# A decoder layer on eight cores: inputs loaded ahead, deeper rings, evacuations moved between engines

## The chip, the cores and the metric

The kernel runs on the eight cores of one Trainium2 chip. Each core has its own engines: TensorE (PE) for matrix products and transposes, VectorE (DVE), ScalarE (ACT), GpSimd (POOL), and the queue engine SyncE (SP). GpSimd and SyncE issue the DMAs here: GpSimd those that cast f32 in memory to bf16 on chip (inputs and weights), SyncE the ones that don't cast (tables, state, stores). All cores run the same program on other tokens and exchange nothing. The metric is the device time in microseconds of the slowest core; lower is better.

## The reference, cut to what matters

One layer of a hybrid decoder: a projection `w_in` feeds three branches (a gated MLP, retention, cross-attention), whose gated sum goes through `w_out`, a layer norm and a SwiGLU network. The change lies in the retention branch and in how its inputs come in:

```python
h = x @ p['w_in']
q = _rotary(h[..., OFF_RQ:OFF_RK].reshape(B, T, R_HEADS, R_QK_DIM), pos)
k = _rotary(h[..., OFF_RK:OFF_RV].reshape(B, T, R_HEADS, R_QK_DIM), pos) * (R_QK_DIM ** -0.5)
vr = h[..., OFF_RV:OFF_RG].reshape(B, T, R_HEADS, R_V_DIM)
o, s_fin = _retention(q, k, vr, ret_s0)
o = (_standardize(o) * p['ret_gn_g'].reshape(R_HEADS, R_V_DIM)).reshape(B, T, R_V_WIDTH)
yb = (jax.nn.silu(h[..., OFF_RG:OFF_MQ].astype(jnp.float32)) * o) @ p['w_proj_b']
...
def step(s, inp):                       # one chunk of 128 tokens
    scores = jnp.einsum('bihd,bjhd->bhij', qc, kc) * dmask[None]
    o = (jnp.einsum('bhij,bjhe->bihe', scores, vc)
         + jnp.einsum('bihd,bhde->bihe', qc, s) * q_decay[None, :, :, None])
    s_new = (s * chunk_decay[None, :, None, None]
             + jnp.einsum('bjhd,bjhe->bhde', kc * k_decay[None, :, :, None], vc))
```

D_MODEL is 2048, there are 8 retention heads with q and k of 128 and v of 256. `_standardize` subtracts the mean and divides by the square root of variance plus 1e-5.

## The kernel before

Each core owns half of a prompt, 1024 tokens (eight tiles of 128, `x_own`), and one tile of sample tokens (16 sequences of 8, `x_smp`), so NT = 9 own tiles. To know the retention state at the start of the second half it recomputes the first half's keys and values (`x_pre`, eight tiles; zeros on cores that own the first half).

The stages follow one another in program order:
- Prefix: the x_pre tiles are loaded by GpSimd (1 MB of f32 each, 512 KB on chip) into a ring of two buffers `xin`, and transposed by TensorE (`load_transpose`), sixteen 128x128 blocks a tile; ScalarE and VectorE each evacuate half a tile.
- B0: for each head and prefix tile, k and v are projected and the state `Tall` is updated. A head's weights come in two loads, k (128 columns) and v (256 columns), into a ring of two `wkv` buffers.
- Own tokens: the nine own tiles are loaded and transposed into `xT`, again through the ring `xin`.
- B: for each head, a pipeline over the nine tiles (`run_pipeline`), five stages one step apart: `b_s0` (project q, k, v in sixteen matmuls of 512 columns; scale; rotary), `b_s1` (transpose q and k), `b_s2` (scores and mask), `b_s3` (output, state update, group norm, gate), `b_s4` (transpose the result into `bT`; for the sample tile also the update of the sequences' own state `s0`). In one step TensorE so works on five tiles. At the step whose number is 3 modulo 9 stand, ahead of the rest, the gate projections of all nine tiles of the head (`b_pre`), and behind it the state update of the last head's sample tile, its store and the load of the next state. A head's weights come in four loads (q, k, v, g) into one of two buffers `wh`; the four write the same buffer and so wait for one another.
- Stages A, C, M, O and the feed-forward network follow, and are not touched.

The order on each engine is the order of the Python code. A small tracker (`Prog`) adds the waits: an instruction waits for the last writer of what it reads, and for the last readers of what it writes. DMAs of one engine are issued in order, so a DMA that waits holds up those behind it. On-chip memory is one `Arena` of 53200 words a partition, taken by first fit; when a region is dropped, what still reads or writes it is kept as `ghosts`, and a new tile on that space waits for all ghosts of the free region it comes from, merged neighbours included. `evac` copies out of PSUM and, when no engine is named, takes ScalarE and VectorE in turn. In B this turn gives VectorE the copy in `b_s1` and ScalarE the one in `b_s4` from the fifth step on.

The functions that the change touches, with the line numbers of the profile:

Of the kernel before, what the change touches and what calls it, by code (L numbers as in the profile page):

```python
# [217 lines left out]
class Arena:  # L218
# [14 lines left out]

    def drop(self, reg):
# [24 lines left out]
def build_program():  # L259
# [55 lines left out]
    with contextlib.ExitStack() as es:  # L315
# [60 lines left out]

        r_cs = A.take(48, "cst_s")
# [38 lines left out]
        for t in range(NPRE):  # L416
            load_transpose(x_pre[t * 128:(t + 1) * 128, :], xP[t])

        def rotary(qf, nqk, cosb, cos_ap, sin_ap, t1, t2, qb):
# [3 lines left out]
            tt('dve', t1.ap[:, 0:nqk, :], qf.ap[:, 0:nqk, :], cs, ALU.mult, [qf, cosb], [t1])  # L423
            tt('dve', t2.ap[:, 0:nqk, 0:64], qf.ap[:, 0:nqk, 64:128], sa, ALU.mult, [qf, cosb], [t2])
            tt('dve', t2.ap[:, 0:nqk, 64:128], qf.ap[:, 0:nqk, 0:64], sb_, ALU.mult, [qf, cosb], [t2])
            tt('dve', qb.ap[:, 0:nqk, :], t1.ap[:, 0:nqk, :], t2.ap[:, 0:nqk, :], ALU.add, [t1, t2], [qb])
# [79 lines left out]
        for t in range(NT):  # L506
            load_transpose(xrows(t), xT[t])
        A.drop(r_xin)

# [17 lines left out]
        r_b = A.take(10900, "bwork")  # L527
        cur = [0]

        def bw(nwords, dtype, name, shape=None, **kw):  # L530
            a0 = cur[0]
            cur[0] += nwords
            assert cur[0] <= r_b.n, (name, cur[0])
            ap = r_b.f32(a0, a0 + nwords) if dtype == F32 else r_b.bf(a0, a0 + nwords)
            if shape:
                ap = ap.rearrange(shape, **kw)
            return r_b.buf(ap, name)
# [12 lines left out]
        bg_b = Ring([bw(128, BF16, "bgb%d" % i) for i in range(3)])  # L550
# [3 lines left out]
        stmp = bw(512, F32, "stmp", "p (b e) -> p b e", b=2)  # L554

        ringA = Ring([PS[0], PS[1]])
# [12 lines left out]
        def b_pre(step):  # L569
# [8 lines left out]
            if step % NT == 3 and step // NT < 8:  # L578
# [63 lines left out]
        def b_s3(it):  # L642
# [19 lines left out]
            else:  # L662
                mm(psO, psO.ap[:, 0:256], sm, sm.ap, vb, vb.ap, True, False)
                for b in range(16):
                    mm(psO, psO.ap[:, 0:256], qmk, qmk.ap[:, b, :], s0bf, s0bf.ap[:, b, :], False, b == 15)
# [650 lines left out]
```

How the kernel before makes its waits and increments, by code:

```python
        def run_stream(e, handle, final=False):  # L153
            waited = {}
            for X in self.streams[e]:
                for d in X.deps:
                    if d.is_dma:
                        s, v = d.anchor.sem, d.dma_val
                    else:
                        if d.eng == 'pe' and e == 'pe':
                            continue
                        s, v = esem[d.eng], d.semval
                    k = id(s)
                    if waited.get(k, 0) >= v:
                        continue
                    waited[k] = v
                    handle.wait_ge(s, v)
                ins = X.fn(handle)
                if X.is_dma:
                    ins.then_inc(X.anchor.sem, 16)
                elif X.need_inc:
                    ins.then_inc(esem[e], 1)
            if final:
                for s, v in final_waits:
                    handle.wait_ge(s, v)
```

## Time and profile before

| | |
|---|---|
| runs shown | 3729.19 and 3973.43 us, median 3851.31 |
| profiled execution | 3732.35 us |
| its span on the slowest core (core 5) | 3730.8 us; the others 3693.8 to 3723.8 |
| mean granted TensorE clock | 0.89 of full speed |
| busy: PE, DVE, ACT, POOL | 78%, 34%, 17%, 13% of the span |
| chain that ended last: PE, DVE, DMA | 62%, 12%, 11% |

The span is the time from a core's first to its last instruction. The chain that ended last is followed back from the last instruction, at each step to what released it. The rows of the trace name tiles by what holds them: `arena` for on-chip memory, `ps` for PSUM; a line number is often that of a helper (L343 `mm`, L397 `trn`, L356 `tt`, L375 `act`, L338 and L340 `evac`, L350 `load`).

### The profile page before, as it was taken

Reading aid. Unit: us, or ns where it says so; the run is one execution under the profiler, and the core shown is the slowest. Engines: PE = TensorE matmul, PEld = TensorE weight load, DVE = VectorE, ACT = ScalarE, POOL = GpSimd, SP = SyncE. Lnnn points to the kernel's source line nnn. Section 1 sums busy time; section 2 is a strip of 40 time slices with the busy share of each in tenths; the row PEclk is TensorE's granted clock in tenths of the full one; section 3 lists DMA queues with packets and bytes.
Section 4 is the critical chain, followed back from the end, with each engine's and each line's share of the span. In section 5 each row is a group of like instructions: output and inputs, shape, how many; then the busy total and the mean of one; then the engine's idle time right before and its main releaser. Section 6 shows DMA issues by size and latency. Waiting matters only on the chain.

```text
span 3730.8 us, 48315 instructions; the slowest of 8 cores (3693.8 to 3730.8 us)
## 1 busy us (share of the span) xinstructions
PE 2918.1 (78%) x17168; PEld 1540.1 (41%) x17168; DVE 1254.4 (34%) x2852; ACT 651.9 (17%) x1307; POOL 472.5 (13%) x439
## 2 busy tenths in 40 slices
PE   4975777767356785479998997675999999999982
PEld 3653444444123443434444443232444444444440
DVE  1432565555434114211121111232333333333326
ACT  1221343333222103101110110132000000000011
POOL 1100000000000010121122211012111111111113
PEclk9987999988677895689999998877999999999996
DMA  7666445541531753685566664614766666666622
GB/s 98 74 95 91 81 87 97 93 81 47 124 40 23 108 74 57 105 88 57 57 59 64 67 67 66 107 40 72 73 68 68 69 68 68 69 68 68 69 46 90
DMA packets 580170, 274.43 MB, mean 74 GB/s; under 512 B 434144, under 2 KB 561120, under 8 KB 578400
## 3 DMA queue, kind: packets, MB, share of 16 engines
q0 software_dynamic: 535568, 205.65, 48.6%
q1 hardware_dynamic: 44368, 65.70, 5.7%
q8 instruction: 143, 2.34, 0.3%
q14 instruction: 91, 0.75, 0.1%
HBM read 447.05 MB, written 29.88 MB: 128 GB/s over the span
## 4 chain that ended last, share of the span: by engine, by line
PE 62%; DVE 12%; DMA 11%; issue 7%; ACT 6%; POOL 1%; DVEq 1%; another core or an unknown queue 0%; ACTq 0%; POOLq 0%; SPq 0%
PE ps L343 24%; PE ps L1169 18%; PE ps L1050 16%; DMA arena<-w_in 6%; DVE arena L356 5%; ACT arena L375 4%; PE ps L890 2%; PE ps L809 2%; DVE arena L1096 1%; ACT arena L338 1%; PE ps L397 1%; DMA arena<-w_out 1%; POOL arena L356 1%; DMA arena<-x_own 1%; DVE arena L362 1%
## 5 line engine op out<-in xcount | busy, mean ns | idle before, releaser
L343 PE MATMUL ps<-arena 128*128 128x512 bf16 (+4 forms) x7208 | 1348.8, 347 | 451.6 <-DVE arena L356 208.4
L343 PEld LDWEIGHTS ps<-arena 128*128 128x128 bf16 x7208 | 692.9, 102 | 1052.4 <-issue 585.6
L356 DVE TENSOR_TENSOR arena<-arena,ps 128x512 f32<-128x512 f32 (+3 forms) x672 | 425.2, 633 | 1270.3 <-PE ps L1169 622.0
L1169 PE MATMUL ps<-arena 128*128 128x512 bf16 (+1 forms) x4224 | 690.0, 326 | 12.4 <-DMA arena<-w_fg 12.4
L1050 PE MATMUL ps<-arena 128*128 128x512 bf16 (+1 forms) x3840 | 647.8, 332 | 62.1 <-DMA arena<-w_in 62.1
L356 DVE TENSOR_TENSOR arena<-arena 128x128 f32<-128x128 f32 (+8 forms) x878 | 385.6, 456 | 445.4 <-ACT arena L375 320.4
L1169 PEld LDWEIGHTS ps<-arena 128*128 128x128 bf16 x4224 | 355.4, 98 | 348.5 <-issue 15.0
L1050 PEld LDWEIGHTS ps<-arena 128*128 128x128 bf16 x3840 | 325.9, 99 | 383.9 <-issue 94.4
L375 ACT ACTIVATE arena<-ps 128x512 f32<-128x512 f32 (+2 forms) x390 | 184.8, 476 | 1685.3 <-PE ps L1169 937.1
L350 POOL DMA_DIRECT2D arena<-w_in x162 | 159.4, 991 | 1644.0 <-PE ps L1050 528.0
L397 PE MATMUL ps<-arena 128*128 128x128 bf16 x1064 | 130.9, 277 | 234.0 <-ACT arena L338 75.3
L375 ACT ACTIVATE arena<-arena 128x1 f32<-128x1 f32 (+5 forms) x262 | 145.0, 554 | 430.1 <-DVE arena L360 191.5
L397 PEld LDWEIGHTS ps<-arena 128*128 128x128 bf16 x1064 | 99.1, 125 | 288.9 <-issue 270.2
L338 ACT ACTIVATE arena<-ps 128x256 bf16<-128x256 f32 (+4 forms) x309 | 146.6, 475 | 290.1 <-PE ps L397 131.5
L350 POOL DMA_DIRECT2D arena<-w_fg x44 | 50.6, 1150 | 850.1 <-PE ps L1169 845.3
L340 DVE COPY arena<-ps 128x256 bf16<-128x256 bf16 (+1 forms) x151 | 61.7, 409 | 252.8 <-ACT arena L338 228.7
L375 ACT ACTIVATE arena<-ps,arena 128x128 f32<-128x128 f32 (+1 forms) x244 | 93.4, 383 | 301.4 <-PE ps L343 244.2
L356 POOL TENSOR_TENSOR arena<-arena 128x2048 f32<-128x2048 f32 x18 | 81.1, 4507 | 346.1 <-DVE arena L356 346.1
L365 DVE SCALAR_TENSOR_TENSOR arena<-arena,ps 128x256 f32<-128x256 f32 (+1 forms) x164 | 77.7, 474 | 82.4 <-PE ps L343 69.1
L356 DVE TENSOR_TENSOR arena<-ps,arena 128x512 f32<-128x512 f32 (+1 forms) x154 | 77.0, 500 | 62.5 <-ACT arena L375 47.5
L375 ACT ACT_TABLE_LOAD x39 | 50.0, 1283 | 230.6 <-DVE arena L360 123.4
L338 ACT ACTIVATE arena<-arena 128x1024 bf16<-128x1024 f32 (+2 forms) x26 | 55.6, 2139 | 112.1 <-POOL arena L356 57.4
(45 smaller groups left out, 679.5 us busy)
## 6 DMA issues: line engine op xcount, KB each, us to landing
arena<-w_in POOLq DMA_DIRECT2D x24, 1024.0 KB, 9.4
arena<-w_in POOLq DMA_DIRECT2D x96, 256.0 KB, 7.6
arena<-w_fg POOLq DMA_DIRECT2D x44, 512.0 KB, 8.0
arena<-w_fu POOLq DMA_DIRECT2D x44, 512.0 KB, 11.0
arena<-w_fd POOLq DMA_DIRECT2D x44, 512.0 KB, 15.7
arena<-w_in POOLq DMA_DIRECT2D x40, 512.0 KB, 7.3
arena<-state SPq DMA_DIRECT2D x8, 2048.0 KB, 8.6
st_s<-arena SPq DMA_DIRECT2D x8, 2048.0 KB, 8.4
```

The source lines that it names most:

```text
L338: P.op('act', lambda e: e.activation(dst_ap, src_ap, AF.Copy), reads=reads, writes=writes)
L340: P.op('dve', lambda e: e.tensor_copy(dst_ap, src_ap), reads=reads, writes=writes)
L343: P.op('pe', lambda e: e.matmul(out_ap, l_ap, r_ap, start=start, stop=stop), reads=[l_b, r_b], writes=[out_b])
L350: P.dma(queue, lambda e: e.dma_start(out=dst_ap, in_=src_ap), dst_b, writes=[dst_b])
L356: P.op(eng, lambda e: e.tensor_tensor(out_ap, a_ap, b_ap, op), reads=reads, writes=writes)
L365: P.op('dve', lambda e: e.scalar_tensor_tensor(out_ap, a_ap, s, b_ap, op0, op1), reads=reads, writes=writes)
L375: P.op('act', lambda e: e.activation(out_ap, in_ap, func, **kw), reads=reads, writes=writes)
L397: P.op('pe', lambda e: e.transpose(out_ap, in_ap, ident_ap), reads=[in_b, identb], writes=[out_b])
L809: e.matmul(a, l, r, start=s, stop=p), reads=[wu] + xT_rd(o, n), writes=[ps])
L890: e.matmul(a, l, r, start=s, stop=p), reads=[wq] + xT_rd(o, n), writes=[ps])
L1050: e.matmul(a, l, r, start=s, stop=p), reads=[w_] + src_bufs, writes=[ps])
L1169: e.matmul(a, l, r, start=s, stop=p), reads=[w_] + tl(x1T, o, n), writes=[ps])
```

## The change

Five things change.
1. The nine own tiles get buffers of their own (`xin_own`) and are loaded right behind the last prefix tile; only their transposes stay where they were.
2. The work tiles of B come out of several free regions (`take_split`), and the rings of q and k, their transposes, v and the gated result get one or two more buffers; the sample tile's v has its own.
3. The copies out of PSUM in `b_s1` and `b_s4` are both put on ScalarE.
4. EPS is no longer added by VectorE, but is the bias of ScalarE's square root, read from a tile of two words that is taken first of all.
5. The state load of the next head stands behind the store in `b_s4`, and that of head 0 in step 0. The rest (a list `deferred` that stays empty, settings read from the environment with their old values) changes nothing in the program.

```diff
+        r_eps = A.take(2, "epsb")
+        EPSB = r_eps.buf(r_eps.f32(0, 2), "epsb")
+        P.op('dve', lambda e: e.memset(EPSB.ap, EPS), writes=[EPSB])
...
-        def load_transpose(src_rows, dstbuf):
-            xi = xin.next()
-            load('pool', xi, xi.ap, src_rows)
+        def load_transpose(src_rows, dstbuf, xi=None):
+            if xi is None:
+                xi = xin.next()
+                load('pool', xi, xi.ap, src_rows)
...
+        r_xin2 = A.take(NT * 1024, "xin_own")
+        xin_own = [r_xin2.buf(r_xin2.bf(i * 1024, (i + 1) * 1024), "xino%d" % i) for i in range(NT)]
+        for t in range(NT):
+            load('pool', xin_own[t], xin_own[t].ap, xrows(t))
...
         for t in range(NT):
-            load_transpose(xrows(t), xT[t])
+            load_transpose(None, xT[t], xi=xin_own[t])
         A.drop(r_xin)
+        A.drop(r_xin2)
...
-        r_b = A.take(10900, "bwork")
+        r_bs = A.take_split(12100, "bwork")
...
-        qk_b = Ring([bw(128, BF16, "qkb%d" % i, "p (j d) -> p j d", j=2) for i in range(5)])
-        qkT = Ring([bw(128, BF16, "qkT%d" % i, "p (j d) -> p j d", j=2) for i in range(4)])
-        v_b = Ring([bw(128, BF16, "vb%d" % i) for i in range(5)])
+        qk_b = Ring([bw(128, BF16, "qkb%d" % i, "p (j d) -> p j d", j=2) for i in range(7)])
+        qkT = Ring([bw(128, BF16, "qkT%d" % i, "p (j d) -> p j d", j=2) for i in range(5)])
+        v_b = Ring([bw(128, BF16, "vb%d" % i) for i in range(7)])
...
         def b_post(step):
-            if step % NT == 3 and step // NT < 8:
-                h = step // NT
-                load('sp', s0, s0.ap, state[:, h, :, :].rearrange("b d e -> d b e"))
+            if step == 0:
+                load('sp', s0, s0.ap, state[:, 0, :, :].rearrange("b d e -> d b e"))
...
-            evac(qT.ap, pv[:, 0:256].rearrange("p (j d) -> p j d", j=2), [psT], [qT])
+            evac(qT.ap, pv[:, 0:256].rearrange("p (j d) -> p j d", j=2), [psT], [qT], eng='act')
...
-            ts('dve', gs_.ap[:, 8:9], gs_.ap[:, 7:8], EPS, None, ALU.add, None, [gs_], [gs_])
-            act(gs_.ap[:, 9:10], gs_.ap[:, 8:9], AF.Sqrt, [gs_], [gs_])
+            act(gs_.ap[:, 9:10], gs_.ap[:, 7:8], AF.Sqrt, [gs_, EPSB], [gs_], bias=EPSB.ap[:, 0:1])
...
+                    if last:
+                        store('sp', st_s[:, h, :, :].rearrange("b d e -> d b e"), s0, s0.ap)
+                        if h + 1 < 8:
+                            load('sp', s0, s0.ap, state[:, h + 1, :, :].rearrange("b d e -> d b e"))
```

On GpSimd, at the start of the program, the queue of loads stands before like this (the w_in rows are B0's weights, the next nine the own tiles, then B's weights):

```order
L350 DMA arena<-cst_b 128x2432
L350 DMA arena<-x_pre 128x2048 x8
L350 DMA arena<-w_in 128x16x128
L350 DMA arena<-w_in 128x16x256
...
L350 DMA arena<-x_own 128x2048 x8
L350 DMA arena<-x_smp 128x2048
L350 DMA arena<-w_in 128x16x128 x2
```

and now so:

```order
L369 DMA arena<-cst_b 128x2432
L369 DMA arena<-x_pre 128x2048 x8
L369 DMA arena<-x_own 128x2048 x8
L369 DMA arena<-x_smp 128x2048
L369 DMA arena<-w_in 128x16x128
L369 DMA arena<-w_in 128x16x256
```

The nine own loads have moved from behind B0's sixteen weight loads to ahead of them.

On VectorE, one steady step of B before (state update, statistics, normalising, gate, the four of the next tile's rotary, copy of q and k, mask):

```order
L365 SCALAR_TENSOR_TENSOR arena<-arena,ps7 128x256
L667 BN_STATS arena<-ps5 128x6
L668 BN_AGGR arena<-arena 128x2
L360 TENSOR_SCALAR arena<-arena 128x1
L671 RECIPROCAL arena<-arena 128x1
L362 TENSOR_SCALAR arena<-ps5,arena 128x256
L356 TENSOR_TENSOR arena<-arena 128x256 x2
L356 TENSOR_TENSOR arena<-arena 128x2x64 x2
L356 TENSOR_TENSOR arena<-arena 128x256
L340 COPY arena<-ps4 128x256
L356 TENSOR_TENSOR arena<-ps2,arena 128x128
```

and now:

```order
L384 SCALAR_TENSOR_TENSOR arena<-arena,ps7 128x256
L712 BN_STATS arena<-ps5 128x6
L713 BN_AGGR arena<-arena 128x2
L715 RECIPROCAL arena<-arena 128x1
L381 TENSOR_SCALAR arena<-ps5,arena 128x256
L375 TENSOR_TENSOR arena<-arena 128x256 x2
L375 TENSOR_TENSOR arena<-arena 128x2x64 x2
L375 TENSOR_TENSOR arena<-arena 128x256
L375 TENSOR_TENSOR arena<-ps2,arena 128x128
```

Two of the step's instructions are gone from VectorE, the one-column addition and the copy.

On ScalarE, the same step before (two scalings and the copy of v, copy of the state, square root, copy of the gated result's transpose):

```order
L375 ACTIVATE arena<-ps0,arena 128x128 x2
L338 ACTIVATE arena<-ps0 128x256
L375 ACTIVATE arena<-arena 128x256
L375 ACTIVATE arena<-arena 128x1
L338 ACTIVATE arena<-ps3 128x2x128
```

and now:

```order
L394 ACTIVATE arena<-ps0,arena 128x128 x2
L357 ACTIVATE arena<-ps0 128x256
L357 ACTIVATE arena<-ps4 128x256
L394 ACTIVATE arena<-arena 128x256
L394 ACTIVATE arena<-arena 128x1
L357 ACTIVATE arena<-ps3 128x2x128
```

The copy of q and k out of `ps4` now stands here, between the copy of v and that of the state.

## Rows read from the trace of the kernel before

**Rows 1.** The page: shares of the chain that ended last, by engine
```profile
PE 62%; DVE 12%; DMA 11%; issue 7%; ACT 6%; POOL 1%; DVEq 1%; another core or an unknown queue 0%; ACTq 0%; POOLq 0%; SPq 0%
```

**Rows 2.** The chain in order of time: start us, us, what
```profile
55.05 11.97 DMA arena<-w_in
67.44 174.93 PE ps L343 x1086
...
273.70 9.56 DMA arena<-w_in
283.80 15.19 DMA arena<-w_in
...
309.21 11.69 DMA arena<-w_in
321.14 9.80 PE ps L343 x32
```

**Rows 3.** Timeline, VectorE at the end of B0: start us, us, engine, line, operation, [idle before]
```profile
244.88 0.42 DVE L365 SCALAR_TENSOR_TENSOR arena<-arena,ps 128x256 f32<-128x256 f32 x1 [0.30 <-PE ps L343]
```

**Rows 4.** Timeline of TensorE, prefix transposes
```profile
25.03 1.86 PE L397 MATMUL ps<-arena 128*128 128x128 bf16 x16 [3.73 <-DMA arena<-x_pre]
...
48.81 1.86 PE L397 MATMUL ps<-arena 128*128 128x128 bf16 x16 [4.16 <-DMA arena<-x_pre]
```

**Rows 5.** Timeline of TensorE, the last eight cv loads
```profile
1576.83 0.56 PE L343 MATMUL ps<-arena 128*128 128x8 bf16 x16 [4.41 <-DMA arena<-cv]
...
1597.99 0.57 PE L343 MATMUL ps<-arena 128*128 128x8 bf16 x16 [2.37 <-DMA arena<-cv]
```

**Rows 6.** Timeline of TensorE: a main group of B
```profile
460.38 3.62 PE L343 MATMUL ps<-arena 128*128 128x512 bf16 x16
```

**Rows 7.** Timeline of GpSimd: issues of two heads' w_in loads
```profile
464.55 1.14 POOL L350 DMA_DIRECT2D arena<-w_in  x1 [52.93 <-PE ps L343]
...
480.06 1.15 POOL L350 DMA_DIRECT2D arena<-w_in  x1 [6.37 <-DMA arena<-w_in]
489.89 1.14 POOL L350 DMA_DIRECT2D arena<-w_in  x1 [8.69 <-DMA arena<-w_in]
546.56 1.14 POOL L350 DMA_DIRECT2D arena<-w_in  x1 [55.53 <-PE ps L343]
...
565.23 1.14 POOL L350 DMA_DIRECT2D arena<-w_in  x1 [8.08 <-DMA arena<-w_in]
```

**Rows 8.** Timeline of VectorE, steady steps of B
```profile
461.40 0.28 DVE L340 COPY arena<-ps 128x256 bf16<-128x256 bf16 x1
...
466.49 0.29 DVE L340 COPY arena<-ps 128x256 bf16<-128x256 bf16 x1
466.69 0.28 DVE L356 TENSOR_TENSOR arena<-ps,arena 128x128 bf16<-128x128 f32 x1
...
467.75 0.18 DVE L668 BATCH_NORM_AGGREGATE arena<-arena 128x2 f32<-128x6 f32 x1
468.04 0.15 DVE L360 TENSOR_SCALAR arena<-arena 128x1 f32<-128x1 f32 x1
...
471.33 0.28 DVE L340 COPY arena<-ps 128x256 bf16<-128x256 bf16 x1
```

**Rows 9.** Timeline of ScalarE, the copy of the state in a steady step
```profile
467.40 0.42 ACT L375 ACTIVATE arena<-arena 128x256 bf16<-128x256 f32 x1 [2.20 <-DVE arena L365]
```

**Rows 10.** Groups of ScalarE by form: xcount | busy us, mean ns | idle before
```profile
L375 ACT ACTIVATE arena<-ps,arena 128x256 f32<-128x256 f32 x28 | 13.3, 474 | 43.3 <-DVE arena L909 34.1 <-PE ps L343 9.2
...
L375 ACT ACTIVATE arena<-ps 128x256 f32<-128x256 f32 x9 | 3.3, 383 | 10.1 <-PE ps L343 10.1
```

**Rows 11.** The chain at the end of B
```profile
991.16 11.37 DMA st_s<-arena
1003.39 22.64 DMA arena<-w_in
```

**Rows 12.** The same seam by windows: us, busy us (count) by engine, PEclk, DMA share, GB/s
```profile
985.00:1045.00 60.00, 0.58 (x2) 0.14 (x2) 3.85 (x6) 2.52 (x4) 5.71 (x5) 0.50 0.88 160
```

More of the change, by code:

```diff
@@ L232, in take, with take_split @@
         raise RuntimeError("arena full allocating %s (%d words); free=%s" % (name, n, [(s, z) for s, z, _ in self.free]))
+    def take_split(self, n, name=''):
+        regs = []
+        left = n
+        while left > 0:
+            chunks = sorted(self.free, key=lambda r: -r[1])
+            if not chunks:
+                raise RuntimeError("arena full (split) allocating %s" % name)
+            sz = min(chunks[0][1], left)
+            for i, (s_, z_, g_) in enumerate(self.free):
+                if s_ == chunks[0][0]:
+                    if z_ == sz:
+                        self.free.pop(i)
+                    else:
+                        self.free[i] = [s_ + sz, z_ - sz, g_]
+                    regs.append(Region(self, s_, sz, list(g_)))
+                    break
+            left -= sz
+        return regs
     def drop(self, reg):
@@ L549, in build_program @@
         on_f = bw(256, F32, "onf")
-        bg_b = Ring([bw(128, BF16, "bgb%d" % i) for i in range(3)])
+        bg_b = Ring([bw(128, BF16, "bgb%d" % i) for i in range(4)])
         qmk = bw(1024, BF16, "qmaskT", "p (b i) -> p b i", b=16)
@@ L554, in build_program @@
         stmp = bw(512, F32, "stmp", "p (b e) -> p b e", b=2)
+        vb_smp = bw(128, BF16, "vbsmp")
+        deferred = []
+        BD = [int(x) for x in _os.environ.get('MK_BD', '1,2,3,4').split(',')]
         ringA = Ring([PS[0], PS[1]])
@@ L577, in b_pre @@
                 bhead[h] = wh
-            if step % NT == 3 and step // NT < 8:
+            if step % NT == min(BD[2], NT - 1) and step // NT < 8:
                 h = step // NT
@@ L591, in b_pre @@
                     act(sg_f[t].ap, psG.ap[:, 0:256], AF.Silu, [psG], [sg_f[t]])
[L592 removed]
+                    tt(ROT_ENG, sg_f[t].ap, sg_f[t].ap, gng.ap, ALU.mult, [sg_f[t], gng], [sg_f[t]])
         def b_post(step):
[L595 to L597 removed]
+            if step == 0:
+                load('sp', s0, s0.ap, state[:, 0, :, :].rearrange("b d e -> d b e"))
+            if deferred:
+                deferred.pop(0)()
         def b_s0(it):
@@ L610, in b_s0 @@
             act(qf.ap[:, 1, :], psA.ap[:, 128:256], AF.Copy, [psA, CS], [qf], scale=kscale[:, which + h:which + h + 1])
-            vb = v_b.next()
+            vb = vb_smp if smp else v_b.next()
             evac(vb.ap, psA.ap[:, 256:512], [psA], [vb], eng='act')
             qb = qk_b.next()
-            rotary(qf, 2, CFO, CFO.ap[:, 0, t:t + 1, :], CFO.ap[:, 1, t:t + 1, :], t1_f, t2_f, qb)
+            if _os.environ.get("MK_ABL", "") == "rot":
+                evac(qb.ap, qf.ap, [qf], [qb], eng='act')
+            else:
+                rotary(qf, 2, CFO, CFO.ap[:, 0, t:t + 1, :], CFO.ap[:, 1, t:t + 1, :], t1_f, t2_f, qb)
             bctx[it] = dict(vb=vb, qb=qb)
@@ L665, in b_s3 @@
                     mm(psO, psO.ap[:, 0:256], qmk, qmk.ap[:, b, :], s0bf, s0bf.ap[:, b, :], False, b == 15)
+            _abl = _os.environ.get("MK_ABL", "")
+            if _abl == "gn":
+                bg = bg_b.next()
+                tt('dve', bg.ap, psO.ap[:, 0:256], sg_f[t].ap, ALU.mult, [psO, sg_f[t]], [bg])
+                c['bg'] = bg
+                return
             gs_ = gst.next()
```

57 lines of the change are left out of this document (31 added, 26 removed).

## The prediction, on record before the change was run

> **What bounds the kernel now.** I began with the chain of waits by engine [rows 1]: TensorE has 62% of it and transfers 11%, that is 0.11 x 3730.8 = 410 us of the span in which nothing but a DMA ends the wait. The chain in order of time then shows where the change can act. The kernel starts with the prefix loads and transposes; TensorE begins the first recurrent stage (B0) at 67.44, after the two loads of its first weights [rows 2]. B0 ends at about 245.3 [rows 3]. From there to 321.14 comes a first seam: nine own-token loads with a ring of two buffers, then the four loads of the first B weights, one after the other, 273.70 to 320.9 [rows 2]. Stage B (eight heads, 321 to 991) has a steady step of nearly 5 us, in which VectorE, ScalarE and TensorE hand work round. A second seam stands behind it, from 991 to 1045. Everything later (2700 us) is not touched: the loads there depend on the same events as before, only their places in the arena differ.
>
> **Part 1: own-token loads moved to the front, cost.** They are issued by GpSimd behind the last x_pre load and ahead of the first w_in load of B0, so B0's weights stand behind nine more transfers in the one queue of GpSimd. What one of them takes has two bounds. The x_pre loads, same size, let TensorE go on at 25.03 and at 48.81 after five more tiles: 4.76 us each [rows 4], but there a ring of two buffers holds back the issue. The cv loads, same size (512 KB written), were issued eight in a row, as the new ones are: the first and the last of their eight consumers start at 1576.83 and 1597.99, seven intervals, so 3.02 us each, and in the order of issue [rows 5]. I take 3.02, since the new loads have nine buffers and no ring either: 9 x 3.02 = 27.2, with 42.8 as the upper end and 22 as the lower (some overlap with the descriptor work of the weights' load). The second of B0's first weight loads was issued at 55.05, when the first had landed, and took 12 us [rows 2]; both just move. TensorE also starts after a longer pause, and over such a pause its granted clock falls to 0.50, the lower level, 1.2 GHz (so in the second seam, see part 4). At 321.14, after one of some 40 us, the first two groups of B (32 matmuls) take 9.80 [rows 2] where two steady ones are 2 x 3.62 = 7.2 [rows 6]; I add 1.5, from 0 to 2.6. **Sum: +28.7, between +22 and +45.**
>
> **Part 2: first seam, gain.** Without the own-token loads on its path the first B weight load goes out when B0's last work is done, 245.3 [rows 3], not at 273.70; its tiles lie on the space of B0's. The nine tiles' transposes (sixteen in 1.86 us, [rows 4], so 17 us in all) run beside it. The four weight loads stay in series, as they fill one buffer. The same four without company cost 480.06 - 464.55 = 15.5 for the first two and 489.89 - 480.06 = 9.8 for the third [rows 7], and the fourth took 11.69 [rows 2]: 37.0. With company it is more: the second took 15.19 before, beside the state and rotary tables, twice its usual 7.8 (half of 15.5). The tables (1.2 MB) now wait for the last transpose, so they and the state load (2 MB) fall on the third and fourth weight loads: 0 to 7.4, I take 4. So TensorE starts B at 245.3 + 0.5 + 41 = 286.8, not 321.1: **-34.3, between -38 and -30.5.** The table loads end near 276 and stay hidden; if they were late, rotary would wait and nothing else.
>
> **Part 3: the steady step of B.** VectorE's copies start at 461.40 and, two steps on, at 471.33: 9.93, so 4.96 a step, now 5.09 and now 4.84 [rows 8]. The ring that sets this goes: main matmuls (3.62, [rows 6]), ScalarE's scaling (two instructions), VectorE's pass over rotary, copy, mask, state, statistics, gate, then the transpose of the gated tile on TensorE, which stands ahead of the main matmuls after next. It goes through VectorE once in two steps; VectorE's own cycle is the shorter step, 4.84, close behind. The diff takes two things from the pass. The copy of the transposed q and k goes to ScalarE: one slot, 466.69 - 466.49 = 0.20 [rows 8]. There a copy of that size costs some 0.4 and fits in ScalarE's pause of 2.20 us ahead of the state copy [rows 9]. Adding EPS on VectorE goes too: its slot is 468.04 - 467.75 = 0.29 [rows 8], minus 0.03 since the statistics' last step is 0.18 long and this 0.15, minus 0.09 because the square root now has a bias by pointer (474 ns against 383 for 128x256 with and without one, [rows 10]): 0.17. So 0.37 less a pass, 0.185 a step. Of a head's nine steps eight are of this kind, four passes on the ring, and one is the long step with the gates and the state update, whose single pass counts in full: 5 x 0.37 = 1.85, and for the two extra passes at the turn into and out of it I put 0.15; 8 x 2.0 = **-16**. If VectorE's own work is the bound, all nine passes count: 8 x 9 x 0.37 = -27; if TensorE or ScalarE takes over, only the long steps and their turns count, some -7.
>
> **Part 4: second seam.** The first-fit arena now puts the s0 tile (sample state) into the hole that the own-token inputs leave, so the load of the next stage's weights no longer lies on it and need not wait for the store of s0. It can go at 991.2 instead of 1003.39, up to -12.2 [rows 11]. But the DMA engines are busy meanwhile with that store and st_p: their share over the seam is 0.88, at a granted clock of 0.50 [rows 12], so the same bytes only move closer. That leaves (1 - 0.88) x 60 = 7 us free; I take **-5, between -12 and 0.**
>
> **Part 5: what costs and brings nothing.** Deeper rings (qk_b, v_b 5 to 7, qkT, bg_b one more, a v tile of its own for the sample): each old slot is read last by TensorE, in order, ahead of the matmuls whose result is to be written there, so the ring never ended a wait. The state reload stands right behind the store of the same tile as before, only written in another function; for head 0 it moves up on a queue that had run ahead anyway (it was issued in the first seam). The `deferred` list stays empty, the stage distances keep 1,2,3,4. One memset of two words is 0.1 us.
>
> **Sum.** 28.7 - 34.3 - 16 - 5 = -26.6 us. The profiled execution took 3732.35 (span 3730.8 and 1.5 around it); it is within 0.1% of the faster of the two runs shown, 3729.19, while the median, 3851.31, is the middle of that and a run of 3973.43 which I leave aside. 3732.4 - 26.6 = 3705.8, forecast **3706**, 0.7% less. With all parts at their good ends it is 22 - 38 - 27 - 12 = -55, so 3677; at the bad ends 45 - 30.5 - 7 - 0 = +7.5, so 3740.
>
> **Rivals.**
> - *The front is dear*: the loads go at the x_pre pace (4.76 each, +42.8 + 1.5 = +44.3, 15.6 more than I took): 3721. For it: eight cores read at once there, and x_pre's pace is the nearest in place. Against it: that pace is the ring's.
> - *VectorE is the bound of B*: its 4.84 a step is only 3% under the ring's 4.96, so each pass may count: -27 for -16: 3695. Against it: its cycle contains the wait for ScalarE's square root, so it is not work alone.
> - *The arena has moved* (slower than before): two words for EPS are taken first, so each tile behind starts 8 bytes later than before, when all began on multiples of 64 bytes; every transfer into the arena gets such a destination. Its place is each stretch where a transfer ends the wait, 410 us [rows 1]. No row shows such a destination; the two ends are nothing, and the spread that like loads have anyway: the first two of a head took 15.5 in one and 565.23 - 546.56 = 18.7 in another [rows 7], 20%, so +82: 3788. It turns my gain into a loss from 26.6 / 410 = 6.5% on. Nothing excludes a gain but no mechanism speaks for one.
> - *The first weights do not go out earlier* (the change doesn't do what it says): if the load must stay behind the transposes, because its space is free only then, it goes at 245.3 + 17 = 262.3, not 245.8, and part 2 gives 273.7 - 262.3 = 11: 28.7 - 11 - 16 - 5 = -3, 3729. Against it: the arena puts this tile on B0's space, and the transposes' inputs lie elsewhere.
>
> For the third rival the Trainium skill has a rule, "DMA: Bandwidth & Descriptors", section How a descriptor splits into AXI transactions: a descriptor that does not begin on the boundary pays for extra beats. By it, as an estimate, a 256-byte row would need 9 beats of 32 bytes for 8, 12% on the transfers, and the sum would end at some 3757. No row of this profile shows it.
>
> **How the numbers follow.** Forecast (3697 to 3716) 0.46; dear front or a seam that gives less (3717 to 3741) 0.24; VectorE bound, or other parts at their good ends (3677 to 3696) 0.18; moved arena (3742 to 3810) 0.10; else 0.02. The range 3680 to 3745 leaves out most of the fourth case and a little of the third, since the bad ends reach 3740 and little of the moved arena's span lies near. About 2% (75 us) is what a measurement of this kernel can tell from no change: faster than 3657 would need twice my gain, 0.03; slower than 3807 only the upper end of the moved arena, 0.03; within 0.94.
>
> **What the changed profile would show.** B0's first matmul near 96, not 67; the loads of x_own all issued in 5 us near 42. Pause between B0 and B about 41 us, not 76, with only transposes in it. Steady step near 4.78. No copy of 128x256 on VectorE in B. Load of the A weights issued at the time of the s0 store. Single transfers alone (a head's first two w_in loads) still 15 to 19 us: if all are longer, the arena has moved the time. The forecast fails if one load at the front takes more than about 6 us, since 9 x 6 eats parts 2 to 4.

## The result and the profile after

The changed kernel takes 3722.53 us (median of 43 runs), the kernel before, run in turn with it on the same chip, 3730.24 us (42 runs). The ratio is 0.9984, with a 95% interval from 0.9977 to 0.999: 6 us less, where 26 were forecast. Runs that the chip disturbed are left out of all ratios here but not of all medians, so the ratio is the number to go by; times in us behind a ratio are worked out from it.

The profiled execution of the changed kernel took 3733.47 us, the longest of the 36 runs behind its ratio, so rows of its slowest core, number 3, lie on the long side. Its page gives the shares of the chain by engine, then the three groups of weight transfers of the feed-forward part (count, KB each, median us from issue to landing). They answer to [rows 1]; TensorE and transfers have a point more, VectorE two less.

```profile
span 3731.9 us, 48232 instructions; the slowest of 8 cores (3686.3 to 3731.9 us)
...
PE 63%; DMA 12%; DVE 10%; issue 6%; ACT 6%; POOL 2%; DVEq 1%; ACTq 0%; POOLq 0%; another core or an unknown queue 0%; SPq 0%
...
arena<-w_fg POOLq DMA_DIRECT2D x44, 512.0 KB, 7.4
arena<-w_fu POOLq DMA_DIRECT2D x44, 512.0 KB, 10.0
arena<-w_fd POOLq DMA_DIRECT2D x44, 512.0 KB, 15.3
```

The chain of the same core in order of time (start us, us, what), to be laid beside [rows 2, 11]:

```profile
41.71 5.20 POOL arena L369 x10
46.91 34.66 DMA arena<-w_in
82.11 13.15 DMA arena<-w_in
95.67 177.70 PE ps L362 x1086
276.39 7.32 DMA arena<-w_in
284.24 8.72 DMA arena<-w_in
293.49 18.71 DMA arena<-w_in
312.89 15.10 DMA arena<-w_in
328.23 8.84 PE ps L362 x32
...
980.91 28.25 DMA arena<-w_in
1009.70 20.79 DMA arena<-w_in
1030.74 9.17 PE ps L362 x32
```

The first of B0's two weight loads now lands 35 us after its issue and TensorE starts at 95.67. The seam between B0 and B is 52.6 us long on this core, not 76. From issue to issue its first two weight loads take 17.1 together (276.39 to 293.49), where 15.5 was forecast; the third and fourth take 18.71 and 15.10. What lies beside them, by windows of the same core (window, us, busy us and count by engine, granted clock of TensorE, DMA share, GB/s):

```profile
290.00:300.00 10.00, 0.00 (x0) 0.00 (x0) 0.00 (x0) 0.00 (x0) 1.14 (x1) 0.50 0.76 237
300.00:310.00 10.00, 0.00 (x0) 0.00 (x0) 0.00 (x0) 0.00 (x0) 0.00 (x0) 0.50 1.08 164
310.00:320.00 10.00, 0.00 (x0) 0.00 (x0) 0.00 (x0) 0.00 (x0) 2.28 (x2) 0.50 0.48 50
```

and the issues of SyncE in that stretch (timeline):

```profile
283.92 4.35 SPq L369 DMA_DIRECT2D arena<-cst_f  x2
288.32 0.42 SPq L369 DMA_DIRECT2D arena<-state  x1
```

From 290 to 310 SyncE's transfers, the state load (2 MB) and tables issued just ahead of the third weight load, move 2.9 of the 4.0 MB, and from 300 to 310 the DMA engines are full. TensorE's granted clock there is 0.50. It was not in the pause at the front (core 3, the same columns; the last x_pre tile is transposed before 60):

```profile
60.00:90.00 30.00, 0.00 (x0) 0.00 (x0) 0.00 (x0) 0.00 (x0) 2.29 (x2) 1.00 0.96 134
90.00:100.00 10.00, 4.33 (x15) 2.06 (x16) 0.00 (x0) 0.00 (x0) 1.14 (x1) 1.00 1.02 104
```

The steady step of B, VectorE's mask instruction (timeline, core 3; to [rows 8]):

```profile
462.98 0.28 DVE L375 TENSOR_TENSOR arena<-ps,arena 128x128 bf16<-128x128 f32 x1
...
468.07 0.28 DVE L375 TENSOR_TENSOR arena<-ps,arena 128x128 bf16<-128x128 f32 x1
...
472.58 0.29 DVE L375 TENSOR_TENSOR arena<-ps,arena 128x128 bf16<-128x128 f32 x1
```

Two steps take 9.60 us where they took 9.93, 4.80 for one; there is no copy of 128x256 on VectorE any more. Last, on core 5, the issues of the final store of s0 (SyncE) and of the next stage's weights (GpSimd), which stand 0.5 us apart and not 12 as in [rows 11]:

```profile
972.98 0.38 SPq L372 DMA_DIRECT2D st_s<-arena  x1
...
973.52 1.14 POOL L369 DMA_DIRECT2D arena<-w_in  x1 [166.54 <-ACT arena L394]
```

One core's times carry that core's luck, so I cut every trace at the same events on all eight cores and took the median: first matmul of B0, first transpose behind it, first matmul of B, last st_s store, first matmul of A, issue of the first w_mk load, of w_out, of w_fg, end. All in us. "Attention, merge" runs from the w_mk load to the w_out load, "feed-forward" from the w_fg load to the end, and "rest" from A's first matmul to the end; the stretches between w_out and w_fg and of A itself have no column.

| kernel | to B0 | B0 | seam 1 | B | seam 2 | attention, merge | feed-forward | rest |
|---|---|---|---|---|---|---|---|---|
| before | 62.6 | 177.3 | 76.0 | 668.6 | 53.0 | 1055.0 | 1142.5 | 2675.7 |
| before, second profile | 61.9 | 177.8 | 75.4 | 669.0 | 53.0 | 1055.6 | 1141.5 | 2673.5 |
| changed | 91.2 | 179.9 | 49.2 | 651.9 | 49.0 | 1062.0 | 1146.2 | 2683.5 |
| e1_eps16 | 93.1 | 178.2 | 51.2 | 652.5 | 48.1 | 1062.2 | 1143.0 | 2682.7 |
| e2_spread | 61.4 | 180.9 | 48.7 | 653.1 | 47.9 | 1065.0 | 1145.3 | 2685.6 |
| e3_b_undone | 92.7 | 180.8 | 47.8 | 669.0 | 48.0 | 1058.8 | 1144.8 | 2679.1 |
| e4_state_late | 89.7 | 180.1 | 42.5 | 651.8 | 48.6 | 1065.9 | 1145.9 | 2693.1 |
| e5_copies_back | 91.8 | 180.1 | 47.8 | 661.2 | 48.4 | 1055.4 | 1144.9 | 2676.2 |
| c1_spread_late | 61.5 | 179.9 | 41.5 | 651.6 | 49.1 | 1057.3 | 1145.2 | 2681.6 |
| c1_eps16 | 63.4 | 177.8 | 42.2 | 653.2 | 48.9 | 1056.0 | 1142.9 | 2676.8 |
| p_place | 61.7 | 177.6 | 39.4 | 652.3 | 54.2 | 1053.5 | 1142.5 | 2674.0 |
| p_align | 61.6 | 179.9 | 74.6 | 669.6 | 53.9 | 1059.3 | 1145.2 | 2681.9 |
| q_wkv | 61.6 | 179.8 | 74.5 | 669.8 | 53.8 | 1054.3 | 1141.7 | 2671.2 |
| q_xp | 64.1 | 177.6 | 76.0 | 668.0 | 53.6 | 1051.2 | 1142.0 | 2669.3 |
| q_32 | 62.5 | 177.3 | 75.7 | 668.4 | 53.5 | 1050.8 | 1142.3 | 2671.2 |

Four parts of the sum can be read off the first and third rows: front +28.6, seam 1 -26.8, B -16.7, seam 2 -4.0. Two more are there that the sum didn't have: B0 +2.6, and 8 us behind A's first matmul. The later stages scatter: within one profile, "rest" differs by 16 to 45 us from core to core, and 8 us are no more than the medians of single profiles can bear.

### The profile page after: what moved, and what is told of

It is laid out like the page before. It is cut to its first block, busy times and chain, and to the rows that moved or that the text cites. A ratio compares the mean times of both kernels' runs of the same rounds, so it can differ in the third digit from the quotient of the medians.

```text
span 3731.9 us, 48232 instructions; the slowest of 8 cores (3686.3 to 3731.9 us)
## 1 busy us (share of the span) xinstructions
PE 2917.0 (78%) x17168; PEld 1519.3 (41%) x17168; DVE 1229.6 (33%) x2709; ACT 675.7 (18%) x1379; POOL 472.4 (13%) x439
## 3 DMA queue, kind: packets, MB, share of 16 engines
q0 software_dynamic: 535568, 205.65, 49.2%
## 4 chain that ended last, share of the span: by engine, by line
PE 63%; DMA 12%; DVE 10%; issue 6%; ACT 6%; POOL 2%; DVEq 1%; ACTq 0%; POOLq 0%; another core or an unknown queue 0%; SPq 0%
PE ps L362 24%; PE ps L1221 18%; PE ps L1102 15%; DMA arena<-w_in 7%; DVE arena L375 5%; ACT arena L394 3%; ACT arena L357 2%; PE ps L942 2%; PE ps L861 2%; DMA arena<-w_out 1%; DVE arena L1148 1%; POOL arena L375 1%; PE ps L419 1%; ACT L394 1%; DMA arena<-x_pre 1%
## 5 line engine op out<-in xcount | busy, mean ns | idle before, releaser
L362 PEld LDWEIGHTS ps<-arena 128*128 128x128 bf16 x7208 | 688.8, 102 | 1094.9 <-issue 617.8
L1221 PEld LDWEIGHTS ps<-arena 128*128 128x128 bf16 x4224 | 351.7, 97 | 349.7 <-issue 12.5
L1102 PEld LDWEIGHTS ps<-arena 128*128 128x128 bf16 x3840 | 322.7, 98 | 394.5 <-issue 102.7
L419 PE MATMUL ps<-arena 128*128 128x128 bf16 x1064 | 120.1, 260 | 199.5 <-ACT arena L357 73.2
L357 ACT ACTIVATE arena<-ps 128x256 bf16<-128x256 bf16 (+4 forms) x381 | 165.4, 459 | 271.4 <-PE ps L419 102.6
L419 PEld LDWEIGHTS ps<-arena 128*128 128x128 bf16 x1064 | 90.0, 117 | 253.3 <-issue 234.4
L359 DVE COPY arena<-ps 128x1024 bf16<-128x1024 bf16 (+2 forms) x79 | 41.2, 522 | 222.8 <-ACT arena L357 195.5
L375 DVE TENSOR_TENSOR arena<-ps,arena 128x512 f32<-128x512 f32 (+1 forms) x154 | 77.1, 501 | 61.6 <-ACT arena L394 46.5
```

The lines of the kernel that those rows point to most:

```text
L357: P.op('act', lambda e: e.activation(dst_ap, src_ap, AF.Copy), reads=reads, writes=writes)
L359: P.op('dve', lambda e: e.tensor_copy(dst_ap, src_ap), reads=reads, writes=writes)
L362: P.op('pe', lambda e: e.matmul(out_ap, l_ap, r_ap, start=start, stop=stop), reads=[l_b, r_b], writes=[out_b])
L375: P.op(eng, lambda e: e.tensor_tensor(out_ap, a_ap, b_ap, op), reads=reads, writes=writes)
L419: P.op('pe', lambda e: e.transpose(out_ap, in_ap, ident_ap), reads=[in_b, identb], writes=[out_b])
L1102: e.matmul(a, l, r, start=s, stop=p), reads=[w_] + src_bufs, writes=[ps])
```

## The experiments

The first idea was that the front and the state load's company are the two prices that the change pays, each by itself. Its rivals were the small ones: the arena's 8 bytes, the rings, luck in the later stages.

**e1_eps16**: the EPS tile gets 64 bytes, so each tile lies on a multiple of 64 again.

```
-        r_eps = A.take(2, "epsb")
+        r_eps = A.take(16, "epsb")
```

> The changed kernel with a tile of 16 words for EPS in place of 2, so that every later tile again begins on a multiple of 64 bytes; nothing else differs. In the changed profile the part of the span behind the second seam (medians over the eight cores) is 12 us longer than before: 7 in the attention stage, 2 in the merge, 3.5 at the end. Theory A, the moved arena slows transfers: this kernel gains 8 to 15 us on the changed one, 3708 to 3715, and the first loads of B are shorter too. Theory B, the 12 us are scatter between executions: within 2 us of the changed kernel, 3720 to 3725, with the later stages in its profile anywhere between the two.

Ratio 0.9970 (0.9954 to 0.9985), -11 us. B0 is back near 178 and the feed-forward part near 1143, while attention, merge and what lies ahead of B are as in the changed kernel. So the 8 bytes seem to have a price of some 5 us, less than the 8 to 15 of theory A and no more than the two intervals can part; p_align and the q kernels below show that it is real and where a part of it lies. On three of the eight cores B0 takes 180.4 to 180.8 all the same, as TensorE waits there 2.6 to 3.2 us for w_in loads.

**e2_spread**: the own-token loads follow two at a time behind the weights of B0's heads.

```
-        for t in range(NT):
-            load('pool', xin_own[t], xin_own[t].ap, xrows(t))
...
                 b0w[h] = wkv
+                for t in range(2 * (h - 1), min(2 * h, NT)):
+                    if t >= 0:
+                        load('pool', xin_own[t], xin_own[t].ap, xrows(t))
```

> The changed kernel with the nine own-token loads issued two at a time behind the weight loads of B0's heads 1 to 5 instead of all ahead of head 0's. Theory A, the nine loads cost their full transfer time at the front because B0's first weights stand behind them in the one queue, and B0 leaves the DMA engines room: B0 starts at 62 to 65 us again, its length stays 177 to 180, and the time falls by 26 to 30, to 3693 to 3697. Theory B, B0's weight loads have little slack, and each pair of own loads (6 us) delays them: the start is as in A but B0 grows by 5 to 20 us, and the time falls by 8 to 22 only.

Ratio 0.9916 (0.9888 to 0.9943), -31 us. TensorE starts at 61.4 again and B0 is 1 us longer in the median: the whole 28.6 us at the front is the place in GpSimd's queue, and B0 has room for most of nine transfers. On two of the eight cores B0 takes 185.6 and 186.4 us, with waits for w_in of 2.9 and 4.2.

**e3_b_undone**: both edits of B's step undone (the two copies again left to the default choice, the add of EPS on VectorE); deeper rings and arena stay.

```
-            evac(qT.ap, pv[:, 0:256].rearrange("p (j d) -> p j d", j=2), [psT], [qT], eng='act')
+            evac(qT.ap, pv[:, 0:256].rearrange("p (j d) -> p j d", j=2), [psT], [qT])
...
-            act(gs_.ap[:, 9:10], gs_.ap[:, 7:8], AF.Sqrt, [gs_, EPSB], [gs_], bias=EPSB.ap[:, 0:1])
+            ts('dve', gs_.ap[:, 8:9], gs_.ap[:, 7:8], EPS, None, ALU.add, None, [gs_], [gs_])
+            act(gs_.ap[:, 9:10], gs_.ap[:, 8:9], AF.Sqrt, [gs_], [gs_])
```

> The changed kernel with the two edits of stage B's step undone: the copies of b_s1 and b_s4 take ScalarE and VectorE in turn, and EPS is added on VectorE. Loads, rings and arena are as changed. If these two edits make the whole difference of stage B (668.6 to 651.8 us, medians over cores), it is back at 667 to 669 and the time rises by 15 to 18, to 3738 to 3741, which is above the kernel before. If the deeper rings have a part of it, the rise is 10 or less.

Ratio 1.0013 (1.0001 to 1.0025), +5 us; B is 669.0, as before. The two edits make all of B's 17 us; the rings, which stay, bring none without them.

**e4_state_late**: head 0's state load waits for a gate tile of B, so it goes out when the weights have landed.

```
-            if step == 0:
-                load('sp', s0, s0.ap, state[:, 0, :, :].rearrange("b d e -> d b e"))
+            if step == BD[2]:
+                P.dma('sp', lambda e: e.dma_start(out=s0.ap, in_=state[:, 0, :, :].rearrange("b d e -> d b e")),
+                      s0, reads=[sg_f[0]], writes=[s0])
```

> The changed kernel, but the first load of the sample state waits for the gate of head 0's tile 0, so that it does not run beside the first weight loads of B. Theory A, the company of this 2 MB load is what made the third and fourth weight loads take 15 to 19 and 10 to 15 us: the seam between B0 and B shrinks from 49 to 41 to 43 us and the time falls by 6 to 8, to 3715. Theory B, the loads are longer because of where their tiles lie, or the tables' load is what they meet: the seam stays at 47 to 49 and the time within 2 of 3722.

Ratio 0.9964 (0.9951 to 0.9977), -13 us, 7 less than the changed kernel. Seam 1 falls from 49.2 to 42.5. The profiled execution, 3732.46 us, is the longest of its eight, so its "rest" of 2693.1 says little. The chain of the same core 3 shows the third and fourth load at 11.53 and 10.92 where they took 18.71 and 15.10:

```profile
273.65 6.82 DMA arena<-w_in
280.99 10.23 DMA arena<-w_in
291.75 11.53 DMA arena<-w_in
303.96 10.92 DMA arena<-w_in
315.12 8.72 PE ps L362 x32
```

**b_again**, the kernel before once more, and **c1_spread_late**, e2's and e4's edits together:

> The kernel before, run once more under a name of its own: it shows what two equal kernels differ by in the time and, in the trace, stage by stage. The change's kernel and the two e1 and e4 spend 2683 to 2693 us from the start of stage A to the end (median of the cores) where the one profile of before has 2676. Theory C (scatter: no time was given back, one profile of before was short in its later stages): this profile has 2680 or more behind A's start, and the ratio to the other runs of before still stays within 0.999 to 1.001. Theory D (the change gives 8 to 12 us back in the later stages): this profile has 2672 to 2680 again, C and M stages at 352 and 703 us, ratio 1.000.

> The changed kernel with the own-token loads sent two at a time behind B0's weights (as in e2) and head 0's state load behind its tile 0 (as in e4). Theory A (the queue at the front costs 28.6 us and the state load's company 7 us, each by itself): start to B0 near 62, first seam 42 to 45 us, sum up to A's start some 35 us less than the changed kernel has; the full time is 6 + 30 + 7 = about 38 to 43 us under before, ratio 0.988 to 0.990. Rival: the own-token loads beside B0's weights have already taken what the state load's delay would give (e2's seam was 48.7), so the two don't add: ratio 0.991 to 0.993, as e2. Theory D adds that 5 to 15 us of it are given back behind A's start, so that the time falls less than A's start does.

b_again: ratio 0.9997 (0.9986 to 1.0009), rest 2673.5. So two profiles of before agree to 2 us in "rest" and theory C (scatter alone) falls; the three q kernels below, which hardly differ from before, have 2669.3 to 2671.2, so a difference of a few us between two single profiles says nothing. c1_spread_late: 0.9881 (0.9861 to 0.99), -44 us; start 61.5, seam 1 41.5: the two add up. The chain of its core 5:

```profile
39.64 8.62 DMA arena<-w_in
48.80 9.81 DMA arena<-w_in
59.02 177.85 PE ps L362 x1086
239.90 6.73 DMA arena<-w_in
247.41 8.63 DMA arena<-w_in
256.59 9.89 DMA arena<-w_in
267.18 9.99 DMA arena<-w_in
277.40 9.25 PE ps L362 x32
```

**sA_before, sA_after**: both kernels cut behind stage A; attention over the cache, merge, output projection and feed-forward part are left out.

```
-        _stop = _os.environ.get("MK_STOP", "")
+        _stop = "A"
```

> The kernel before, ended behind stage A (the x_pre and own-token part, B0, B, A with their outputs): it leaves out attention over the cache, merge, the output projection and the feed-forward part. It is the base for the same cut of the changed kernel; from the profile of before it should take 1245 to 1265 us.

> The changed kernel with the same cut behind stage A, leaving out the same parts. By the profiles A starts 15 us earlier in it than in before, and A is as long. Theory D (the gain up to A is real in every run and is given back behind A): it takes 13 to 18 us less than the same cut of before, where the full kernels differ by 6. Theory C' (the gain up to A in one profile was luck, the kernels differ by 6 there already): 4 to 8 us less. A third way, that the slowest core is another one at this point and the medians mislead: 8 to 12 us less.

1243.4 us (four runs, 1240.8 to 1251.39; a fifth took 1322.82) against 1227.4 (four runs, 1223.91 to 1231.44): 16 less. The gain up to A is real, near three times what the whole kernel shows; some 10 us are given back behind it.

**p_align, p_place, e5_copies_back**: the 8 bytes alone; the old places of the tiles behind B; the copies alone. `take_top`, new in p_place, takes a tile from the upper end of the arena. p_place has the spread loads and the late state load too.

```
 (p_align, on before)
+        r_eps = A.take(2, "epsb")
         r_cs = A.take(48, "cst_s")
 (p_place, on c1_spread_late with A.take(16, "epsb"))
-        r_xin2 = A.take(NT * 1024, "xin_own")
+        r_xin2 = A.take_top(NT * 1024, "xin_own")
...
-        A.drop(r_xin2)
...
+        A.drop(r_xin2)
         r_bs = A.take_split(12100, "bwork")
 (e5_copies_back, on the changed kernel)
-            evac(qT.ap, pv[:, 0:256].rearrange("p (j d) -> p j d", j=2), [psT], [qT], eng='act')
+            evac(qT.ap, pv[:, 0:256].rearrange("p (j d) -> p j d", j=2), [psT], [qT])
...
-            evac(bT[t].ap[:, 2 * h:2 * h + 2, :], pv2[:, 0:256].rearrange("p (j d) -> p j d", j=2), [psT2], [bT[t]], eng='act')
+            evac(bT[t].ap[:, 2 * h:2 * h + 2, :], pv2[:, 0:256].rearrange("p (j d) -> p j d", j=2), [psT2], [bT[t]])
```

> The kernel before with nothing added but an unused tile of two words at the arena's start, so every tile behind lies 8 bytes off the multiples of 64 bytes, as in the changed kernel, and in the same order as before. So far the feed-forward part took 1142.6, 1141.6 and 1143.0 us in the three profiles with multiples of 64 and 1144.8 to 1146.1 in the five with the 8 bytes. The moved arena as a small cost: feed-forward part 1144.8 or more, 2675 + 3 to 8 from A's start to the end, full time 1.001 to 1.003 of before. The moved arena as forecast in the prediction's rival: 82 us, 1.02. Rival (the 3 us are scatter): feed-forward part 1141 to 1143, ratio 0.999 to 1.001. If the whole give-back of 8 to 12 us behind A is the 8 bytes, attention and merge together are 1062 us or more here, where before has 1055.

> c1_spread_late (own-token loads two at a time, late state load), with 16 words for EPS and the nine own-token tiles at the top of the arena, dropped once the B weights and s0 have their places: from A on each tile now lies as in the kernel before, 64 bytes on. s0 lies where it did before, so the second seam's 4 us should be lost again (53, not 49). Theory P (the later stages pay 8 us for other places in the arena or the waits that these bring): attention and merge together return from 1062 to 1067 to 1055, A's start to the end to 2674 to 2677, and the time is c1's 3685 + 4 - 8 = 3681 or somewhat below. Theory R (what is given back hangs on the cores reaching these stages earlier or on something else in the change): they stay at 1062 or more, A's start to the end 2680 or more, time 3685 to 3690.

> The changed kernel with the two copies of transposed tiles (q and k, gated) of stage B back where they went before (on VectorE), EPS still in the square root's bias. By my working the copy is 0.20 of the 0.37 us a pass, the EPS step 0.17: B takes 651.8 + 0.20/0.37 x 17 = 661 us, the full time 9 us above the changed kernel's. Rival 1 (the copies alone count, the EPS step lies in VectorE's slack): 668 or 669, as with both undone. Rival 2 (the EPS step alone counts): 652 to 654.

p_align: ratio 1.0023 (1.0011 to 1.0036), +8.6 us (4 to 13) from two unused words. B0 is 2.3 longer than the mean of the two profiles of before, the feed-forward part 3.2, attention and merge 4.0. The first two come back in each pair of kernels that differ by the 8 bytes; the third does not (1062.0 and 1062.2 in the changed kernel and e1_eps16). p_place: 0.9865 (0.9849 to 0.988), -50 us, 3675.55 in the median, with c1_eps16 the fastest kernel of the study. Its second seam is 5 us longer, as s0 lies where it did before; its rest is 2674.0, as theory P said, but its tiles begin on multiples of 64 too, so it does not part the places from the 8 bytes. e5_copies_back: 1.0007 (0.9986 to 1.0027); B is 661.2, so the EPS edit is worth 7.6 us and the copies 9.3, where the working had 7.8 and 9.2.

In the windows of B0 below TensorE is busy throughout and no transfer ends a wait, so the 8 bytes can't act through one there. How many matmuls TensorE does in 30 us of B0 shows it (windows of core 5: window, us, busy us and count, granted clock, DMA share, GB/s). First the kernel before, then the changed one, both at full granted clock:

```profile
110.00:140.00 30.00, 30.00 (x191) 1.00 0.62 70
140.00:170.00 30.00, 30.00 (x190) 1.00 0.63 77
170.00:200.00 30.00, 30.00 (x190) 1.00 0.55 67
```
```profile
110.00:140.00 30.00, 30.00 (x188) 1.00 0.46 54
140.00:170.00 30.00, 30.00 (x188) 1.00 0.63 71
170.00:200.00 30.00, 30.00 (x188) 1.00 0.66 78
```

**q_wkv, q_xp, q_32** are the kernel before with only B0's weights moved by 8 bytes, only its stationary tiles moved by 8, and the whole arena moved by 32.

```
 (q_wkv)
+        r_p1 = A.take(2, "pad")
         r_wkv = A.take(2 * 3072, "wkv")
+        r_p2 = A.take(14, "pad")
 (q_xp)
+        r_p1 = A.take(2, "pad")
         r_xP = A.take(16 * NPRE * 128 // 2, "xTpre")
+        r_p2 = A.take(14, "pad")
 (q_32)
+        r_eps = A.take(8, "epsb")
         r_cs = A.take(48, "cst_s")
```

> The kernel before with only the tile of B0's weights moved by 8 bytes, the rest on multiples of 64. B0's matmuls stream these weights (384 columns each). Theory M (the moving operand is read more slowly when it is 8 bytes off): B0 takes 180 us instead of 177.5 and 187 to 188 matmuls fit into 30 us, while everything behind is as before. Theory S (the stationary operand, or the prefix tiles as such): 177.5, 190 to 191. Theory T (the transfers into the weights' tile): 180 us too, but in waits for the loads, with the pace between them at 190.

> The kernel before with only the tiles of the transposed prefix (B0's stationary operand) moved by 8 bytes. Theory M: B0 177.5 us, 190 to 191 matmuls in 30 us. Theory S: 180 us, 187 to 188 in 30 us.

> The kernel before with the whole arena moved by 32 bytes. If only multiples of 64 are read at full pace: B0 180 us. If 32 will do: B0 177.5 and the feed-forward part 1142, A's start to the end 2675.

B0 takes 179.8, 177.6 and 177.3 us. The same windows of core 5, in that order:

```profile
110.00:140.00 30.00, 30.00 (x188) 1.00 0.60 64
140.00:170.00 30.00, 30.00 (x187) 1.00 0.68 85
```
```profile
110.00:140.00 30.00, 30.00 (x190) 1.00 0.70 74
140.00:170.00 30.00, 30.00 (x190) 1.00 0.70 83
```
```profile
110.00:140.00 30.00, 30.00 (x190) 1.00 0.72 83
140.00:170.00 30.00, 30.00 (x190) 1.00 0.53 59
```

This is theory M: TensorE streams a moving operand of 384 columns 1.3% more slowly when it begins 8 bytes off a multiple of 64 (counted from the arena's start); 32 bytes off costs nothing, and for the stationary operand 8 bytes cost nothing. Other offsets were not tried. Within a group of sixteen the starts of two neighbouring matmuls lie 162.5 ns apart in before, q_xp and q_32, and 164.9 in q_wkv, p_align and the changed kernel, the same with the DMA engines under 10% busy as over 60%; so it isn't the weights' transfers either. q_wkv's later stages are as in before.

**c1_eps16** asks whether that is all that is given back.

```
 (on c1_spread_late)
-        r_eps = A.take(2, "epsb")
+        r_eps = A.take(16, "epsb")
```

> c1_spread_late with 16 words for EPS, so that its arena is on multiples of 64 bytes again, in the changed kernel's order of tiles. If the 8 bytes are all that is given back: B0 177.5, A's start to the end 2674 to 2676, ratio 0.985 to 0.986 (c1_spread_late's 0.988 less 9 us), a little below p_place, which pays 5 us in the second seam. If the order of the tiles costs something behind A too: A's start to the end 2680 or more, ratio 0.987 to 0.988.

Ratio 0.9865 (0.9842 to 0.9889), -50 us, level with p_place. B0 177.8 and the feed-forward part 1142.9 are back; the rest is 2676.8, just above the 2674 to 2676 of the theory that the 8 bytes are all, and under the 2680 of its rival. Its attention and merge take 1056.0. Over all profiles that pair takes 1050.8 to 1055.6 in the five of the old order that have no 8-byte shift there, 1053.5 in p_place and 1055.4 to 1065.9 in the eight of the changed order. That looks like a few us for the new order, but the three lowest of the eight, 1055.4, 1056.0 and 1057.3, show how much it scatters. It stays open.

## Why the prediction was wrong in size

The forecast was 26.6 us less, the measured gain is 6. Two steps failed: the company of the state load was priced at 4 us and cost some 11.5, and the 8-byte shift, which costs 4 to 13 us by itself, stood in no term of the sum. Step by step:

- **Part 1, the front: right, with some luck in the number.** +28.6 measured, 28.7 forecast. The pace of the cv loads was the one to take, and the dear front (15.6 more) is out. e2 shows that the queue position is all of it. But the nine loads cost 28.6 and not 27.2 (3.2 each for 3.02), and the 1.5 for a lower clock behind the pause did not come: the granted clock stays 1.00 from 60 to 100 us, and B0 has nothing extra beyond what p_align has. The two errors offset.
- **Part 2, first seam: wrong size.** -26.8 for -34.3. The first load goes out when B0 ends, as worked out, and the first two take 17.1 from issue to issue on core 3 for 15.5. The term that failed is the company of the state load and the tables on the third and fourth weight loads: "0 to 7.4, I take 4". What the seam has beyond the loads alone is 4 + 7.5 = 11.5. The windows show the DMA engines full beside the third load, and e4, which moves the state load alone, takes 6.7 of it out in the median of the cores (on core 3 the two loads are 7.2 and 4.2 shorter). The other 4.8 no run parts; the tables still run beside the loads in e4. My upper bound of 7.4 came from one load of before that shared its time [rows 2]; here two did. The end of -30.5 was too good by 3.7.
- **Part 3, B: right.** -16.7 for -16, and the step 4.80 for 4.78. e5 parts it into 7.6 and 9.3 us, in the proportion of the working's 0.17 and 0.20; e3 shows that nothing else in B counts. The VectorE-bound rival (-27) is out by its size. That the ring passes VectorE once in two steps was argued from one pair of steps, and no run tests it.
- **Part 4, second seam: right.** -4.0 for -5. The weights go out with the store of s0, 12 us earlier, but of that only 4 arrive: the first load now runs beside the store's traffic and takes longer (28.25 us on core 3, where it took 22.64 on before's core 5); p_place, with s0 back in its old place, is 5 us longer here (54.2 for 48.9 to 49.1).
- **Part 5: right for the rings** (e3). "Everything later is not touched" was wrong: the rest is 8 to 10 longer, and B0, for which the sum had nothing, 2.6.
- **The rival of the moved arena was true in kind and wrong in place and price.** I priced it on the 410 us of transfer waits [rows 1] with +82, and gave it a range of its own far off. p_align shows +8.6, and q_wkv that in B0 it acts on TensorE's reading of the moving operand, where the chain of waits shows only TensorE's busy time, 62% of the span. 5.5 of the 8.6 lie in B0 and the feed-forward part; the rest is within the interval. It should have been a term of the sum with a small price, next to the other parts, not a separate case. The rule of the Trainium skill that I had cited beside it ("DMA: Bandwidth & Descriptors", How a descriptor splits into AXI transactions: extra beats when a descriptor starts off the boundary) finds no support in the traces. Its boundary is 256 bytes, so the working's 9 beats for 8 took for granted that before's tiles began on such multiples; counted from the arena's start they did not, as the first tile is 192 bytes long. The page of p_align's profile has

```profile
arena<-w_fg POOLq DMA_DIRECT2D x44, 512.0 KB, 6.8
arena<-w_fu POOLq DMA_DIRECT2D x44, 512.0 KB, 10.1
arena<-w_fd POOLq DMA_DIRECT2D x44, 512.0 KB, 14.9
```

against 7.5, 10.4 and 15.7 in b_again. Whatever the extra beats cost, these transfers do not take 12% more.

Put right: -26.6 + 7.5 (company) + 8.6 (the 8 bytes) = -10.5; the other parts together are within 1 us of the forecast. What is left to -6, some 4 us, is no more than the interval of the 8.6 itself; it may be that, or the order of the tiles behind A. No run parts them. The four largest terms nearly cancel (28.6 against 26.8 + 16.7 + 4.0), so an error of 7 us in one of them was bound to show. c1_spread_late shows what the change was worth without its two prices, -44 us, and p_place and c1_eps16 without the third, -50.

## What to carry to other kernels

A load that is moved ahead should stand behind what the next stage needs first, spread over a stage whose DMA share has room: the same nine loads cost 28.6 us in a row and 1 us in pairs, in the median of the cores. Where transfers fill a seam, look at each other transfer of the same stretch, the state load of 2 MB here, and price its whole overlap. Pad a small constant in an allocator, or (not tried here) give it a place behind the large tiles, and when an allocation moves, look at the pace of matmuls per window and not only at the waits.

## What the runs showed of the hardware

- At full granted clock TensorE does 187 to 188 of B0's matmuls (384 moving columns, 2 bytes each) in 30 us when the moving operand begins 8 bytes off a multiple of 64, and 190 to 191 when it is 0 or 32 bytes off. The feed-forward part (512 columns) is 1144.8 to 1146.2 us in the seven kernels shifted by 8 bytes and 1141.5 to 1143.0 in the other eight. There too it is pace and not waits: from 300 to 900 us behind the first w_fg load TensorE does 3361 to 3363 matmuls in the changed kernel and p_align and 3368 to 3370 in before and b_again, on the cores whose rows are complete. But no single tile was moved alone there.
- Such a shift doesn't change the busy time that the profile gives one matmul (326 ns for 128x384 in b_again and p_align alike). It shows in the count per window and in a stage's length.
- Weight loads into tiles moved by 8 bytes take no longer: seam 1 is 41.5 us in c1_spread_late and 42.2 in c1_eps16.
- A pause does not always lower TensorE's clock: from 60 to 95.67 us of the changed kernel's core 3 TensorE has nothing to do, and the granted clock stays 1.00; in the windows from 290 to 320, in the seam behind B0, it is 0.50. The first matmuls behind the first pause are slow all the same, 15 in 4.33 us where B0's later pace gives 27, and so they are in before, 9 from 67.44 to 70.
